# Two token quarters behind a mixer, weight loads that wait for transposes, and an inverse root without its last factor

## The edit

Behind a mixer the four plain blocks of the second token half are done first for tokens 512 to 767, then for 768 to 1023, each into its half of the same PSUM bank; the seven-product part starts its turn of banks at 6. From the second tile on, GpSimd issues the first three seven-product weight loads of such an FFN only after a transpose has landed: the first after chunk 5's, the next two after chunk 7's. In `dve_rsqrt` the last multiplication by a constant is left out; its argument is scaled by `RS` where it is made.

```diff
+RK = (0.703952253, 2.38924456)
+RS = (0.5 * RK[0] ** 3) ** -2
...
     def pe_ffn(self, e, w, s):
         n = self.n
-        for u in range(2 * F0):
+        parts = [(u, u // F0 * 512, 512) for u in range(2 * F0)]
+        if s % 6 in (2, 5):
+            parts = parts[:F0] + [(u, t0, 256) for t0 in (512, 768) for u in range(F0, 2 * F0)]
+        for u, t0, m in parts:
             g, fc = u // F0, u % F0
...
+            lo, last = t0 - 512 * g, t0 + m == 512 * g + 512
             self.pe_slot(w, key, 0)
-            self.pe_x(w, s, 4 * g, 4 * g + 4)
-            self.pe_open(w, b, ("silu", (s, u)))
+            self.pe_x(w, s, t0 // 128, (t0 + m) // 128)
+            if lo == 0:
+                self.pe_open(w, b, ("silu", (s, u)))
             for k in range(KD):
-                ins = e.matmul(self.bank(b), wg[:, k, f2:f2 + 128], self.xT(k, g * 512, g * 512 + 512),
+                ins = e.matmul(self.bank(b, lo, lo + m), wg[:, k, f2:f2 + 128], self.xT(k, t0, t0 + m),
                                start=k == 0, stop=k == KD - 1)
-            ins.then_inc(*n.up("gate", (s, u)))
+            if last:
+                ins.then_inc(*n.up("gate", (s, u)))
...
         self.bx, self.by, self.bz = {}, {}, {}
-        self.turn = 0
+        self.turn = 6 if s % 6 in (2, 5) else 0
...
     def dve_rsqrt(self, e, w, off, m):
...
-        w.wait_ge(*n.now("vstep"))
-        e.tensor_scalar(r, r, k3, None, ALU.mult).then_inc(*n.tick("vstep"))
         return r
...
     def dve_ln(self, e, w, s, c):
...
-        e.tensor_scalar(self.f32(sm + 64, 1), self.f32(sm + 52, 1), EPS[s % 6], None,
-                        ALU.add).then_inc(*n.tick("vstep"))
+        e.tensor_scalar(self.f32(sm + 64, 1), self.f32(sm + 52, 1), EPS[s % 6], RS, ALU.add,
+                        ALU.mult).then_inc(*n.tick("vstep"))
         r = self.dve_rsqrt(e, w, sm + 64, 1)
         w.wait_ge(*n.at("g_row", s))
+        w.wait_ge(*n.now("vstep"))
...
     def gpsimd_program(self, e):
...
+            if key[0] >= 6 and key[0] % 6 in (2, 5) and key[1] == "w" and key[2] < 3:
+                c = 5 if key[2] == 0 else 7
+                w.wait_ge(*n.at("xT%d" % c, (key[0], c)))
             for event in over:
                 w.wait_ge(*n.at(*event))
```

More of the change, by code:

```diff
@@ L428, in pe_ffn @@
             b = DOWN_PAIR[u % 4]
+            lo, last = t0 - 512 * g, t0 + m == 512 * g + 512
             self.pe_slot(w, key, 0)
-            self.pe_x(w, s, 4 * g, 4 * g + 4)
-            self.pe_open(w, b, ("silu", (s, u)))
+            self.pe_x(w, s, t0 // 128, (t0 + m) // 128)
+            if lo == 0:
+                self.pe_open(w, b, ("silu", (s, u)))
             for k in range(KD):
-                ins = e.matmul(self.bank(b), wg[:, k, f2:f2 + 128], self.xT(k, g * 512, g * 512 + 512),
+                ins = e.matmul(self.bank(b, lo, lo + m), wg[:, k, f2:f2 + 128], self.xT(k, t0, t0 + m),
                                start=k == 0, stop=k == KD - 1)
-            ins.then_inc(*n.up("gate", (s, u)))
+            if last:
+                ins.then_inc(*n.up("gate", (s, u)))
             self.pe_slot(w, key, 1 if s < 12 else 0)
-            self.pe_open(w, b + 1, ("h", (s, fc, g)))
+            if lo == 0:
+                self.pe_open(w, b + 1, ("h", (s, fc, g)))
             for k in range(KD):
-                ins = e.matmul(self.bank(b + 1), wu[:, k, f2:f2 + 128],
-                               self.xT(k, g * 512, g * 512 + 512), start=k == 0, stop=k == KD - 1)
-            ins.then_inc(*n.up("up", (s, u)))
+                ins = e.matmul(self.bank(b + 1, lo, lo + m), wu[:, k, f2:f2 + 128], self.xT(k, t0, t0 + m),
+                               start=k == 0, stop=k == KD - 1)
+            if last:
+                ins.then_inc(*n.up("up", (s, u)))
         self.bx, self.by, self.bz = {}, {}, {}
-        self.turn = 0
+        self.turn = 6 if s % 6 in (2, 5) else 0
         for fc in range(F0, KF):
@@ L786, in act_mixer_a @@
             w.wait_ge(*n.at("gelu_v", (s, c, 3)))
-            e.activation(self.vln(c), vt, AF.Square, scale=float(2048.0 ** -0.5),
+            e.activation(self.vln(c), vt, AF.Square, scale=float((RS / 2048.0) ** 0.5),
                          accum_out=self.f32(sm + 16, 1)).then_inc(*n.up("sq", (s, c)))
@@ L866, in act_mixer_b @@
                     w.wait_ge(*n.at("gT%d" % self.gt_sem(u - 1, c), (s, u - 1, c)))
-                e.activation(square, self.bank(by), AF.Square, scale=float(512.0 ** -0.5),
+                e.activation(square, self.bank(by), AF.Square, scale=float((RS / 512.0) ** 0.5),
                              accum_out=self.f32(sm + 4 * (4 + c), 1)).then_inc(*n.up("ysq", (s, u, c)))
@@ L889, in vector_program @@
         w.wait_ge(*n.at("aconst", ("ep", 3)))
-        e.tensor_scalar(ep, ep, 256.0 * GN_EPS, None, ALU.mult).then_inc(*n.up("vconst", "epsB"))
+        e.tensor_scalar(ep, ep, RS * 256.0 * GN_EPS, None, ALU.mult).then_inc(*n.up("vconst", "epsB"))
         for k in range(12):
@@ L905, in dve_rsqrt @@
         xi, yi = self.i32(off, m), self.i32(off + 4 * m, m)
-        k0, k1 = 0.703952253, 2.38924456
-        k2 = 3.0 / (k0 * k0)
-        k3 = 0.5 * k0 * k0 * k0
+        k1, k2 = RK[1], 3.0 / (RK[0] * RK[0])
         w.wait_ge(*n.now("vstep"))
@@ L1151, in dve_mixer_a @@
             w.wait_ge(*n.now("vstep"))
-            e.tensor_tensor(sq, nm, nm, ALU.mult).then_inc(*n.tick("vstep"))
+            e.scalar_tensor_tensor(sq, nm, RS, nm, ALU.mult, ALU.mult).then_inc(*n.tick("vstep"))
             w.wait_ge(*n.now("vstep"))
-            e.scalar_tensor_tensor(self.f32(sm + 64, 1), self.f32(sm + 16, 1), LN_EPS, sq, ALU.add,
+            e.scalar_tensor_tensor(self.f32(sm + 64, 1), self.f32(sm + 16, 1), RS * LN_EPS, sq, ALU.add,
                                    ALU.subtract).then_inc(*n.tick("vstep"))
```

## What the kernel has to compute

```python
def swiglu(x, w_gate, w_up, w_down):
    return (jax.nn.silu(x @ w_gate) * (x @ w_up)) @ w_down

def reference(x, ...):
    for i in range(DEPTH):            # DEPTH = 2
        f = swiglu(x, ffn_w_gate[i, 0], ffn_w_up[i, 0], ffn_w_down[i, 0])
        x = layer_norm(ALPHA * x + 0.5 * f, ln_g[i, 0], ln_b[i, 0])
        # layer 0: chunked causal spatial gating (A); layer 1: multi-scale retention (B)
        h = mixer(x)
        x = layer_norm(ALPHA * x + h, ln_g[i, 1], ln_b[i, 1])
        f = swiglu(x, ffn_w_gate[i, 1], ffn_w_up[i, 1], ffn_w_down[i, 1])
        x = layer_norm(ALPHA * x + 0.5 * f, ln_g[i, 2], ln_b[i, 2])
    return x
```

## The kernel as it stood

| what | value |
|---|---|
| time, three runs | 5607.69 us median, 5596.78 to 6346.76 |
| profiled execution | 5620.54 us; span of its slowest core 5618.9 us (other cores from 5564.8) |
| busy share | PE 93%, DVE 60%, ACT 32%, PEld 42% |
| chain that ended last | PE 75%, DMA 10%, DVE 8%, issue 4% |
| L433, gate of the plain blocks | 1004 matmuls 128x512, mean 399 ns, 117.7 us idle before it |
| L555, mixer A, 128x128 matmuls | 512, 50.2 us busy in all |
| L433, weight loads | 1024, median 98 ns |
| longest piece of the chain between 1985 and 2065 us | DMA arena<-arena (a transpose), 34.39 us from 2001.42 |
| granted clock | 1.00 in 2002 to 2016 us, 0.61 in 2016 to 2040, 0.85 in 2040 to 2057 |
| w_copy weight loads | 1792 KB each, median 8.7 us from issue to landing |
| L924, last factor of the root | 0.15 us |

### Profiler output for the unedited kernel

One profiled execution on the slowest core, in us unless ns is written; L12 is line 12 of the kernel. 1 busy time (PEld: TensorE's weight loads), 2 busy tenths in 40 slices (PEclk: granted clock), 3 DMA queues, 4 the chain that ended last, 5 costly groups with the idle time before them and its releaser, 6 DMA issues.

```text
span 5618.9 us, 76633 instructions; the slowest of 8 cores (5564.8 to 5618.9 us)
## 1 busy us (share of the span) xinstructions
PE 5216.8 (93%) x23846; PEld 2361.9 (42%) x24332; DVE 3347.0 (60%) x6433; ACT 1792.6 (32%) x3134; POOL 295.9 (5%) x453
## 2 busy tenths in 40 slices
PE   6789897898899989999899999999999999999999
PEld 2334343343344434444344444444444444444444
DVE  5556564666465655566655574656655566656665
ACT  3231312242322422425223324224341343243431
POOL 1000100000100000000000000000000000000000
PEclk8999998999999999999999999999999999999999
DMA  9767968898875356653585234344446333344342
GB/s 190 147 132 125 189 111 176 154 160 162 185 210 143 94 128 137 174 186 110 146 195 203 83 101 142 103 154 146 133 141 194 114 103 120 119 162 128 111 139 100
DMA packets 558314, 807.21 MB, mean 144 GB/s; under 512 B 323296, under 2 KB 455392, under 8 KB 514400
## 3 DMA queue, kind: packets, MB, share of 16 engines
q0 software_dynamic: 200624, 485.52, 35.3%
q1 hardware_dynamic: 357296, 316.76, 20.8%
HBM read 692.08 MB, written 170.92 MB: 154 GB/s over the span
## 4 chain that ended last, share of the span: by engine, by line
PE 75%; DMA 10%; DVE 8%; issue 4%; ACT 1%; SPq 0%; DVEq 0%; POOL 0%; ACTq 0%; POOLq 0%
PE ps L417 27%; PE ps L491 12%; PE ps L490 11%; PE ps L530 4%; PE ps L547 4%; DMA arena<-ffn_w_up 4%; PE ps L611 3%; PE ps L638 3%; PE ps L600 3%; DMA arena<-arena 3%; PE ps L433 3%; PE ps L439 2%; DVE arena L937 1%; DVE arena L946 1%; DVE arena L954 1%
## 5 line engine op out<-in xcount | busy, mean ns | idle before, releaser
L417 PE MATMUL ps<-arena 128*128 128x512 bf16 x7903 | 1785.3, 384 | 165.2 <-DVE arena L1118 105.3
L491 PE MATMUL ps<-arena 128*128 128x512 bf16 x3832 | 1457.6, 380 | 10.3 <-DMA arena<-ffn_w_down 2.6
L490 PE MATMUL ps<-arena 128*128 128x512 bf16 x3693 | 1405.3, 381 | 27.6 <-DVE arena L937 14.4
L417 PEld LDWEIGHTS ps<-arena 128*128 128x128 bf16 x8064 | 793.2, 99 | 1150.4 <-issue 236.2
L490 PEld LDWEIGHTS ps<-arena 128*128 128x128 bf16 x3840 | 376.8, 98 | 490.8 <-issue 42.4
L491 PEld LDWEIGHTS ps<-arena 128*128 128x128 bf16 x3840 | 376.8, 98 | 454.3 <-issue 5.8
L715 ACT ACTIVATE arena<-arena 128x1024 bf16<-128x1024 f32 x168 | 176.4, 1055 | 1173.9 <-DVE arena L958 1056.3
L1118 DVE TENSOR_TENSOR arena<-arena,ps 128x512 f32<-128x512 f32 x288 | 197.7, 687 | 499.5 <-ACT arena L757 499.5
L937 DVE SCALAR_TENSOR_TENSOR arena<-arena,ps 128x1024 f32<-128x1024 f32 x192 | 234.0, 1219 | 300.4 <-PE ps L491 270.1
L1134 DVE TENSOR_TENSOR arena<-arena,ps 128x512 f32<-128x512 f32 x288 | 198.1, 688 | 298.9 <-PE ps L417 298.9
L433 PE MATMUL ps<-arena 128*128 128x512 bf16 x1004 | 256.6, 399 | 117.7 <-DMA arena<-arena 109.8
(11 more groups left out here) (133 smaller groups left out, 4993.6 us busy)
## 6 DMA issues: line engine op xcount, KB each, us to landing
arena<-w_copy POOLq DMA_DIRECT2D x108, 1792.0 KB, 8.7
arena<-m_copy POOLq DMA_DIRECT2D x84, 1024.0 KB, 5.9
w_copy<-arena SPq DMA_DIRECT2D x36, 1792.0 KB, 11.5
arena<-ffn_w_down POOLq DMA_DIRECT2D x40, 1024.0 KB, 11.5
arena<-d_copy POOLq DMA_DIRECT2D x40, 1024.0 KB, 6.4
m_copy<-arena SPq DMA_DIRECT2D x28, 1024.0 KB, 9.4
arena<-ffn_w_gate POOLq DMA_DIRECT2D x52, 512.0 KB, 11.6
arena<-ffn_w_up POOLq DMA_DIRECT2D x52, 512.0 KB, 17.7
```

Of the source, the lines that this page charges most:

```text
L417: ins = e.matmul(self.bank(b), wt[:, k, :], mv, start=k == 0 and j in (1, 2, 5), stop=k == 3 and j in (2, 3, 4), skip_group_check=True)
L490: e.matmul(self.bank(b0), lhs, wt[:, fi, 0:512], start=f == 0, stop=last)
L491: ins = e.matmul(self.bank(b0 + 1), lhs, wt[:, fi, 512:1024], start=f == 0, stop=last)
```

## Forecast, written ahead of the run

TensorE (93% busy) was taken as the bound. Gains of 74 (waits), 12 (clock) and 2 us (root), less 4 (activation sums) and 4 us (later loads), made 80, cut to 70: 5538 us, range 5508 to 5572 us.

## Measured

Change in run time: -1.6%.

The changed kernel took 0.984 of the time of before (95% interval 0.980 to 0.988), best executions 5516.6 and 5517.1 us against 5596.8 and 5598.8 us. A second chip gave 0.986 (0.983 to 0.988).

A forecast was written before the change was run, and what follows sets the result against it.

The forecast's parts named there:

- Where the kernel is bound: TensorE, 93% busy, bounds; the change acts on its transpose waits behind the mixers, 81.2 us in eight seams and small ones.
- The ordinary wait: In each seam, the first quarter needs only chunks 4 and 5, so it covers up to 7 us of the wait.
- The collision with weight loads: Wait beyond 7 us comes from transposes colliding with 1.8 MB loads; holding them removes it; 74 us gained with the quarters.
- From this core to the slowest core: Reported time is the slowest core's; the 24 us wait need not stand in others, so 80 us is cut to 70.
- The clock: In the second half after each wait, TensorE kept busy avoids the 0.85 granted clock: 1.5 us per seam, 12 us gained.
- The new wait for the activation sums: In each seam's last quarter, VectorE's three 2.4 us turns outlast TensorE's work: 0.5 us per seam, 4 us lost.
- Later weight loads: Weight loads issued later, in the seams, may cost another 4 us.
- The root: Dropping the factor, 0.15 us per root, shortens normalisation chains that are mostly hidden: 2 us gained.
- The way to a slower kernel: Weight loads not overlapping 256-column matmuls cost 12.5 us per seam, 100 us in all; time near 5630 us.
- The sum: All gains and costs together: 80 us gained on the profiled core, before the cut to 70 for the slowest core.

## Review

### Why the prediction was right, and which terms it missed

The prediction was 5538 us with a range of 5508 to 5572 us; 0.984 of 5607.7 us is 5518 us, inside it and 20 us below the forecast. Below, a seam is the stretch on TensorE from the first plain block of a feed-forward stage behind a mixer to its first seven-product matmul; there are eight, two in each tile. The main cause of the gain is that TensorE no longer waits in them for transposed activations.

**Where the kernel is bound.** It was said that TensorE's waits behind the mixers are what the change acts on. Right, and it is the main cause of the outcome: the eight seams took 327.3 us before and 251.7 us with the change, 75.6 us less, on average over the cores, and the median core ran 76.3 us less (5580.0 to 5503.7 us). The profiled executions behind the seam times, on two chips, differ by 87.4 us, so 11.8 us more than the seams; 8.8 of these lie elsewhere in the first tile, and no run shows their cause.

**The ordinary wait, up to 7 us per seam.** It was said that tokens 512 to 767 are ready two normalisations before the last ones, so that a quarter of 7 us of work covers the wait. Right: with the quarters alone the median core took 46 us less, 5 to 7 us in the seams without a collision. The waits for transposes in the plain blocks, outside the first 480 us, went from 81.0 to 2.6 us on core 0.

**The collision with weight loads.** It was said that what exceeds the ordinary wait comes from transposes that share the DMA engines with 1.8 MB loads. Right: with only the loads held, the seam of tile 2 after mixer A fell from 50.1 to 34.1 us and that of tile 3 from 41.9 to 33.5 us. In that seam on core 0 two transposes took 32.1 and 24.7 us beside the loads before; after, 3.9 us by the median. It was more than shared bandwidth: for 8 us both together moved only 39 GB/s. Only with both parts is that seam at 27.8 us; their gains add (46 and 20 us alone, 68 us together).

**From this core to the slowest core.** The sum was 80 us for core 6, and the forecast was cut to 70 us because the 24 us wait "need not stand in the others". This is the step that failed. The wait stood in all eight cores, from 14.2 to 24.2 us: that seam took 44.4 to 54.4 us in every one, and 27.8 to 28.0 us in all after. The slowest core gained more than the median core, not less: 83 against 76 us on the second chip, and 90 against 68 us with the old root on another. Over the cores the seams summed to 319.7 to 341.4 us before and to 248.7 to 255.6 us in the whole change, so the cores came closer together in them; but core 6, 29 us slower than the average core in the profile of before, lost only 3.5 of these in the seams. What else made the slowest core gain more is open.

**The clock.** It was said that some 12 us come back because TensorE no longer falls in clock. Right: of the 75.6 us that the seams lost, their waits account for 86.7 - 23.9 = 62.8 us, which leaves 12.8 us of faster work, and the mean granted clock of the six seams in tiles 2 to 4 rose from between 0.78 and 0.90 to between 0.97 and 1.00. Windows of core 0 (busy times by engine, then the granted clock, DMA share and GB/s), before: first half, wait, second half; after, both halves:

```profile
1994.70:2008.50 13.80, 13.75 (x64) 6.13 (x63) 11.22 (x27) 2.94 (x3) 1.06 (x2) 1.00 1.14 161
2008.50:2031.00 22.50, 0.58 (x3) 0.19 (x3) 3.37 (x7) 2.63 (x4) 0.00 (x0) 0.56 0.95 194
2031.00:2046.70 15.70, 15.65 (x64) 6.66 (x64) 7.14 (x17) 2.39 (x4) 0.00 (x0) 0.86 0.23 94
```

```profile
1967.00:1981.00 14.00, 13.95 (x66) 6.44 (x66) 11.12 (x25) 4.04 (x5) 0.56 (x1) 1.00 0.83 170
1981.00:1995.00 14.00, 13.96 (x128) 12.46 (x128) 8.19 (x18) 3.92 (x7) 1.07 (x2) 1.00 0.94 300
```

TensorE stood still, and in the 15.7 us behind the wait the granted clock was 0.86 of 2.4 GHz on average; now it is 1.00 throughout. After mixer A the part of the seam beyond the waits fell from 30.3 to 27.8 us (tile 4). After mixer B it fell by about 1 us only. A wait of 2.6 us remains there, and behind the same wait the clock fell in some cores and not in others. Whole change, seam after mixer B in tile 3, core 0 and core 3:

```profile
3949.76:3980.52 30.76, 28.15 (x194) 18.58 (x193) 22.84 (x47) 7.58 (x11) 1.58 (x3) 1.00 0.60 184
3957.13:3989.54 32.41, 29.79 (x193) 19.45 (x192) 22.83 (x47) 7.57 (x11) 1.58 (x3) 0.95 0.62 195
```

**The new wait for the activation sums.** It was put at 0.5 us per seam, from three turns of 2.4 us on VectorE behind the first 1.7 us, against TensorE's last quarter and its next 1.7 us. The mechanism is right: the wait is 0.54 us, and a turn takes 2.34 us. The size was luck in part, as the forecast's own terms, 8.9 against 8.7 us, give 0.2 us.

**A wait not forecast.** The first quarter was taken to start at once. After mixer B it does not: its first up product goes into the PSUM bank that the first hidden block's product must have read, and VectorE gets to that only after the last normalisation. It costs 2.6 us in each of four seams, 10 us in all. Core 0 after, TensorE and then VectorE:

```profile
2677.24 1.04 PE L443 MATMUL ps<-arena 128*128 128x256 bf16 x8
2680.84 1.03 PE L451 MATMUL ps<-arena 128*128 128x256 bf16 x8 [2.56 <-DVE arena L1113]
```

```profile
2678.81 1.28 DVE L968 SCALAR_TENSOR_TENSOR arena<-arena 128x1024 f32<-128x1024 f32 x1
2680.01 0.68 DVE L1113 TENSOR_TENSOR arena<-arena,ps 128x512 bf16<-128x512 f32 x1
```

After mixer A the last normalisation ends earlier (its last step starts at 1978.46 us against a first quarter at 1980.82 us), and there is no such wait. Before the change this wait lay hidden under the one for the transposes. That a different bank or order would remove it was not tried.

**Later weight loads.** Put at 4 us. They cost nothing that can be seen: TensorE's waits for these loads were 5.5 us before and 5.4 us in the whole change on average over the cores (2.7 to 11.1 and 2.0 to 13.1 us by core).

**The root.** Put at 2 us. On one chip the whole change was 7.0 us below the same kernel with the old root, and the root alone gave 5 us, each difference good to some 3 us. 5.0 of the 7.0 us lie in the seams, above all after mixer B (about 1 to 1.5 us each in tiles 2 to 4), where VectorE's backlog is what the new wait ends on. The chain got only 0.06 us shorter per chunk (7.64 to 7.58 us), as the factor had run beside the subtraction. Eight times 0.06 us is 0.5 us a seam, and the wait fell by about that, from 3.2 to 2.6 us in tiles 3 and 4 (in tile 2 from 3.6 to 2.6 us). The rest is the clock: of the 24 seams after mixer B in tiles 2 to 4 (eight cores each) 6 kept a granted clock of 1.00 with the old root and 16 with the new one, and with the new root a seam at 1.00 takes 30.8 to 31.2 us, one at 0.95 32.4 to 32.6 us.

**The way to a slower kernel.** It was that 256-column matmuls would pay for their weight loads, 98 ns each. They do not: they follow one another every 109 ns, with 128 weight loads in a 14.0 us window at full clock. What was said against it, that the mixer's 128-column matmuls take 98 ns each with their loads, misread busy time as spacing. Core 6 before:

```profile
415.19 0.39 PE L555 MATMUL ps<-arena 128*128 128x128 bf16 x4
415.41 1.89 PE L547 MATMUL ps<-arena 128*128 128x512 bf16 x8
```

Four of them take 0.39 us from the first start to the last end, but the next group starts 0.22 us after their first start: 56 ns each, less than the 98 ns of a weight load, so the loads are hidden there too. The conclusion stood, on stronger ground than was given. The Trainium skill, "TensorE: Matmul & The Clock Gate", section "Step-by-step: what each phase is for", says that the next weights load while the current matmul runs; the trace agrees at 256 columns, by the 109 ns above.

**The sum.** On average over the cores the plain blocks' waits for transposes fell from 106.1 to 33.1 us, 73.0 us (74 forecast); the clock gave 12.8 us (12 forecast), the activation sums cost 3.2 us (4; 0.5 us in six of the eight seams), the wait not forecast 9.4 us (0), the loads nothing (4). That makes 73.2 us of the 76.3 by which the median core fell; the root's gain is inside these terms. The sum of 80 us came near the median core's gain in part because its misses cancel: the wait that it left out against the loads that cost nothing and the root that gave more. Of the 20 us between forecast and result 10 are the discount for the slowest core; the other 10 are what the slowest core gained beyond the sum, and their cause is open.

### What to carry to other kernels

Before a wait seen on one core is discounted, look at the same stretch on every core; a collision set by the program's order is in all of them. Where a transpose with small packets shares the engines with bulk loads that nothing needs yet, try holding the loads until it has landed, as it paid here. When a wait is taken away by splitting work, ask which buffer the first new piece writes, and whether the engine that frees it has a backlog, for that is the next wait.

### What the runs showed of the hardware that was not expected

Beside two bulk loads of 1792 KB two transposes of a 128x1024 bf16 tile took 32.1 and 24.7 us in place of 3.0 us, and for 8 us loads and transposes together moved 39 GB/s, where the loads and transposes of the next stretch moved 324 GB/s. A TensorE wait of 22 us cost another 2 us after its end: the granted clock was 0.56 during it and 0.86 in the 15.7 us behind it. Matmuls of 128 columns, each with its own weight load of 98 ns, followed one another every 56 ns in groups of four. An operation on one value per partition (0.15 us) that nothing next in order waits for is nearly free on VectorE: the next operation started 0.07 us after it.
